# Down-projection of one layer: first pairs split in the up-projection, samples in two column tiles, last pairs tile by tile

### What does this kernel compute?

```python
mix = jnp.concatenate([attn, c], axis=-1) @ w_out
x = x + _rmsnorm(mix, g_post_mix)
h = _rmsnorm(x, g_pre_ffn)
u = h @ w_up                                   # 1024 -> 2 x 2816
u_ext = jnp.concatenate([ffn_hist, u], axis=1)
u = _causal_dwconv(u_ext, w_ffn_dw, b_ffn_dw)
gate, val = jnp.split(u, 2, axis=-1)
f = (jax.nn.silu(gate) * val) @ w_down         # 2816 -> 1024
x = x + _rmsnorm(f, g_post_ffn)
```

### What was edited?

The first two pairs of the down-projection are rounded and split by ScalarE, GpSimd and VectorE within the last two column tiles of the up-projection, in buffers of their own places; `wd` has four buffers in place of two, and TensorE goes on to the first pair when the banks that it needs are emptied. The order of the tiles within a pair, the banks, and the place of the transposes of the states (`states_to_rows`, now behind the third pair) change with it. The samples' tile is multiplied in plain float32 with each half of the contraction in a column tile of 64; VectorE adds the two halves, in the output projection too. In the last pair of the first half and the last two pairs of the second, TensorE finishes one token tile after the other, samples first. Behind the last matmuls VectorE alone scales and adds rows, where ScalarE and GpSimd had the left half.

```diff
+            def samples_down(nh, kk):
+                for k2 in range(2):
+                    ins = pe.matmul(y_banks[nh][4][64 * k2:64 * k2 + 64, :], fT[kk][:, k2, TP_:TOK],
+                                    wd[(11 * nh + kk) % 4][:, k2, :], start=(kk == 0), stop=(kk == 10))
+                return ins
...
             def down_pair(nh, kk):
-                slot, first, final = (11 * nh + kk) % 2, kk == 0, kk == 10
-                pe.wait_ge(s["wd_lo"], 11 * nh + kk + 1)
-                pe.wait_ge(s["ft_lo"], 11 * nh + kk + 1)
-                steps = [(k2, t) for t in range(TT) for k2 in range(2)] if final else [(k2, t) for k2 in range(2) for t in range(TT)]
-                for k2, t in steps:
...
+                down_ready(nh, kk)
+                for t in range(4):
...
+                    for k2 in range(2):
+                        down(nh, kk, k2, t)
...
+                samples_down(nh, kk).then_inc(s["dn_done"], 1)
+
+            def down_last(nh, pairs):
+                for kk in pairs:
+                    down_ready(nh, kk)
+                for t in XO:
+                    for kk in pairs:
+                        if t == 4:
+                            ins = samples_down(nh, kk)
+                        else:
+                            down(nh, kk, 0, t)
+                            ins = down(nh, kk, 1, t)
+                    ins.then_inc(s["y_done"], 1)
...
-            pe.wait_ge(s["ux_put"], 4 * FT_N)
-            for nh in range(2):
-                for kk in range(11):
-                    down_pair(nh, kk)
-                    if nh == 0 and kk == 0:
-                        states_to_rows()
+            pe.wait_ge(s["ux_put"], 4 * FT_N - 4)
+            for kk in range(10):
+                down_pair(0, kk)
+                if kk == 2:
+                    states_to_rows()
+            down_last(0, [10])
+            pe.wait_ge(s["ul_put"], 11)
+            for kk in range(9):
+                down_pair(1, kk)
+            down_last(1, [9, 10])
```

In the output projection (`mix_half`, TensorE) and its rows (`mix_rows`, VectorE):

```diff
+                if t == 4:
+                    for e in range(2):
+                        k = 2 * part + e
+                        for x in range(2):
+                            ins = pe.matmul(Z[nh][64 * x:64 * x + 64, :], mixT[:, 4 * x + k, TP_:TOK],
+                                            wo[:, 4 * x + k, nh * TP_:(nh + 1) * TP_], start=(k == 0), stop=(k == 3))
...
+                if t == 4:
+                    for nh in range(2):
+                        cols = slice(nh * TP_, (nh + 1) * TP_)
+                        dve.wait_ge(s["mo_done"], 2 * t + nh + 1)
+                        mo.then(dve.tensor_copy(upperM[0:m, :], Z[nh][64:64 + m, :]))
+                        dve.tensor_tensor(m4[0:m, cols], Z[nh][0:m, :], upperM[0:m, :], ALU.add).then_inc(s["m4_put"], 1)
```

ScalarE's splits (the waits of `split_pair` for its slot: before, `dn_done` from n = 2 on; now as shown), and VectorE's and GpSimd's:

```diff
+                if n == 0:
+                    act.wait_ge(s["wu_lo"], FT_N - 1)
+                elif n == 1:
+                    act.wait_ge(s["up_done"], 4 * FT_N - 4)
+                elif n == 12:
+                    act.wait_ge(s["y_done"], TT)
+                elif n >= 2:
+                    act.wait_ge(s["dn_done"], n - 1 if n < 12 else n - 2)
...
+                if f == FT_N - 2:
+                    split_pair(0, 0)
+                elif f == FT_N - 1:
+                    split_pair(0, 1)
                 put_up(f, 0)
...
+                if f == FT_N - 1:
+                    rest_pair(0)
+                    rest_pair(1)
                 dve.wait_ge(s["taps_put"], f + 1)
...
+                if f == FT_N - 1:
+                    rest_down(0)
+                    rest_down(1)
                 pool.wait_ge(s["ux_put"], 4 * f + 4)
```

The end of the rows:

```diff
-                if t:
-                    scale_left(t - 1)
-            scale_left(TT - 1)
...
+                dve.scalar_tensor_tensor(yo[0:m, t, 0:TP_], y0[0:m, t, :], r2[0:m, t:t + 1], x1[t][0:m, 0:TP_], ALU.mult, ALU.add)
                 dve.scalar_tensor_tensor(yo[0:m, t, cols], yo[0:m, t, cols], r2[0:m, t:t + 1], x1[t][0:m, cols],
-                                         ALU.mult, ALU.add).then_inc(s["yo_ready1"], 1)
+                                         ALU.mult, ALU.add).then_inc(s["yo_ready"], 1)
...
-                pool.tensor_tensor(yo[0:m, t, 0:TP_], yo[0:m, t, 0:TP_], x1[t][0:m, 0:TP_], ALU.add).then_inc(s["yo_ready0"], 1)
```

More of the change, by code:

```diff
@@ L191, in build_layer @@
         rowsF = home("rowsF", 44984, 2 * DFF)
[L192 to L196, removed]
+        wd = [home(f"wd{i}", (24576, 25600, 18432, 19456)[i], 2, TP_) for i in range(4)]
+        wdhi = [home(f"wdhi{i}", (10752, 14336)[i], 2, TP_, dt=F32R) for i in range(2)]
+        wdlo = [home(f"wdlo{i}", (11776, 15360)[i], 2, TP_, dt=F32R) for i in range(2)]
+        fThi = [home(f"fThi{i}", (12800, 16384)[i], 2, TOK, dt=F32R) for i in range(2)]
+        fTlo = [home(f"fTlo{i}", (30784, 4608)[i], 2, TOK, dt=F32R) for i in range(2)]
         y0 = home("y0", 0, TT, TP_)
         gFfn = home("gFfn", 2560, D)
-        yo = home("yo", 3584, TT, D)
+        yo = home("yo", 33024, TT, D)
+        y4 = home("y4", 3584, 2, TP_)
+        upper = home("upper", 6144, TP_)
+        m4 = home("m4", 26624, D)
+        upperM = home("upperM", 27648, TP_)
         junkY = home("junkY", 8704, TP_)
@@ L238, in build_layer @@
             xa_loaded xb_loaded  wpw_loaded gpost_loaded histf_loaded wo_loaded gffn_loaded
-            wu_full0 wu_full1 wd_full0 wd_full1
+            wu_full0 wu_full1 wd_full0 wd_full1 wd_full2 wd_full3
             stored_k stored_v stored_ks stored_cv stored_ffn stored_y
@@ L251, in build_layer @@
             pw_done pw_put hf_done hf_put
-            mo_done mo_sq mo_sum mo_rt t1_put x1_ready x1_sq x1_rt h2_ready h2_done h2_raw h2_hi h2_put
+            mo_done m4_put mo_sq mo_sum mo_rt t1_put x1_ready x1_sq x1_rt h2_ready h2_done h2_raw h2_hi h2_put
             wu_hi wu_lo up_done ux_put taps_put last_put g_conv g_sig cv_done ft_ready ul_done ul_put
             wd_hi wd_lo ft_hi ft_lo dn_done
-            y_done y_sq y_sum y_rt y_inv y0_put yo_left yo_ready0 yo_ready1""".split()
+            y_done y_sq y_sum y_rt y_inv y0_put y4_put yo_ready""".split()
         s = {n: sem(n) for n in names}
@@ L269, in build_layer @@
         wu_full = [s["wu_full0"], s["wu_full1"]]
-        wd_full = [s["wd_full0"], s["wd_full1"]]
+        wd_full = [s[f"wd_full{i}"] for i in range(4)]
         HEADS_AT = {4: 0, 5: 4}
@@ L407, in load_down @@
                 nh, kk = n // 11, n % 11
-                sp.dma_start(wd[:, n % 2, :, :], w_dn[:, 2 * kk:2 * kk + 2, nh * TP_:(nh + 1) * TP_]).then_inc(wd_full[n % 2], 16)
+                if n in (2, 3):
+                    sp.wait_ge(s["wu_lo"], FT_N)
+                elif n == 14:
+                    sp.wait_ge(s["y_done"], TT)
+                elif n >= 4:
+                    sp.wait_ge(s["dn_done"], n - 3 if n < 14 else n - 4)
+                sp.dma_start(wd[n % 4][:, :, :], w_dn[:, 2 * kk:2 * kk + 2, nh * TP_:(nh + 1) * TP_]).then_inc(wd_full[n % 4], 16)
             sp.wait_ge(s["h2_put"], 2 * TT)
@@ L412, in _ @@
             load_down(1)
-            sp.wait_ge(s["ft_ready"], FT_N)
-            sp.wait_ge(s["last_put"], FT_N)
-            sp.dma_start(gFfn[:, :], a["g_post_ffn"][0].partition_broadcast(P)).then_inc(s["gffn_loaded"], 16)
             for n in range(2, 22):
-                sp.wait_ge(s["wd_lo"], n - 1)
                 load_down(n)
+                if n == 3:
+                    sp.wait_ge(s["ft_ready"], FT_N)
+                    sp.wait_ge(s["last_put"], FT_N)
+                    sp.dma_start(gFfn[:, :], a["g_post_ffn"][0].partition_broadcast(P)).then_inc(s["gffn_loaded"], 16)
             sp.wait_ge(s["ul_put"], 11)
@@ L421, in _ @@
             sp.dma_start(a["ffn_s"][0].rearrange("b w n -> (b w) n"), rowsF[2:18, :]).then_inc(s["stored_ffn"], 16)
-            for t in range(TT):
-                sp.wait_ge(s["yo_ready0"], t + 1)
-                sp.wait_ge(s["yo_ready1"], t + 1)
+            for i, t in enumerate(XO):
+                sp.wait_ge(s["yo_ready"], i + 1)
                 dst = a["y_p"][0, t * P:(t + 1) * P, :] if t < 4 else a["y_s"].rearrange("b t n -> (b t) n")
@@ L438, in build_layer @@
         bank8 = [OB, SM, TB0, TB1, SC0, SC1, Z0, Z1]
-        y_banks = [[Z0, Z1, SC0, SC1, TB0], [TB1, OB, SM, Z0, Z1]]
+        y_banks = [[OB, SM, TB0, TB1, SC0], [Z0, Z1, SC1, OB, SM]]
         @block.tensor
@@ L697, in mix_half @@
                     pe.wait_ge(s["t1_put"], 2 * (t - 1) + nh + 1)
+                if t == 4:
[4 more added lines that the diff above has]
+                                            wo[:, 4 * x + k, nh * TP_:(nh + 1) * TP_], start=(k == 0), stop=(k == 3))
+                    if part:
+                        ins.then_inc(s["mo_done"], 1)
+                    return
                 for k in range(4 * part, 4 * part + 4):
@@ L865, in _, with down @@
                     up_group(f, n)
-            def down_pair(nh, kk):
```

(136 more changed lines are left out.)

### What does the profiler show before the change?

How to read it: one execution, slowest core, us unless ns; L and a number is a source line. 1 busy time by engine, 2 the same in 40 slices (tenths; PEclk the granted TensorE clock), 3 DMA queues, 4 the chain that set the end, 5 groups by cost and what they waited for, 6 DMA issues and landing times.

```text
span 1159.3 us, 19670 instructions
## 1 busy us (share of the span) xinstructions
PE 976.0 (84%) x7564; PEld 728.1 (63%) x7564; DVE 661.5 (57%) x915; ACT 446.2 (38%) x890; POOL 465.8 (40%) x413
## 2 busy tenths in 40 slices
PE   2498899787878796857979888999999995999995
PEld 1356665353544354535545558999999994777773
DVE  0759584636545467664461336888888886313214
ACT  1315665666576443424231213333333332134323
POOL 1002846748393522350000325456545652133443
PEclk9799899888889798987988898999999998899998
DMA  9679998979797774996934211322232221022232
GB/s 331 218 247 290 313 299 284 323 233 329 257 328 252 265 236 134 320 370 206 326 86 133 86 37 37 99 84 73 75 109 73 73 73 39 35 86 78 73 87 82
DMA packets 155208, 205.21 MB, mean 177 GB/s; under 512 B 10097, under 2 KB 75634, under 8 KB 155072
## 3 DMA queue, kind: packets, MB, share of 16 engines
q1 hardware_dynamic: 154619, 202.33, 52.8%
q10 hardware_dynamic: 495, 1.62, 0.5%
HBM read 198.59 MB, written 5.68 MB: 176 GB/s over the span
## 4 chain that ended last, share of the span: by engine, by line
PE 60%; DVE 14%; POOL 12%; ACT 8%; issue 3%; DMA 2%; POOLq 0%; SPq 0%; DVEq 0%; ACTq 0%
POOL conv L1691 10%; PE tp L839 6%; PE z L839 6%; PE sc L839 5%; PE z L880 5%; PE z L699 5%; PE ob L839 3%; PE sm L839 3%; PE sc L880 3%; PE tp L880 3%; PE z L589 3%; PE sc L511 2%; PE ob L565 2%; PE z L602 2%; DMA wk<-in_w_in 2%
## 5 line engine op out<-in xcount | busy, mean ns | idle before, releaser
L1691 POOL TENSOR_TENSOR conv<-conv,prod 128x576 f32<-128x576 f32 x120 | 170.4, 1420 | 106.2 <-ACT prod L1024 91.1
L1319 DVE STREAM_TRANSPOSE kT<-kN 128x2048 f32<-128x2048 f32 x64 | 145.4, 2296 | 27.8 <-PE sc L511 15.2
L1728 POOL TENSOR_TENSOR wulo<-wu,wuhi 128x2048 fp32r<-128x2048 f32 x22 | 102.5, 4659 | 23.9 <-ACT wuhi L1139 23.9
L1023 ACT ACTIVATE prod<-glu,consts 128x512 f32<-128x512 f32 x124 | 88.9, 717 | 47.8 <-POOL conv L1691 44.7
L1763 POOL TENSOR_TENSOR wdlo<-wd,wdhi 128x1024 fp32r<-128x1024 f32 x22 | 57.4, 2610 | 107.0 <-ACT wdhi L1256 107.0
L1634 DVE TENSOR_TENSOR cvo<-cvo,sg 128x576 f32<-128x576 f32 x22 | 89.3, 4059 | 0.0
L1612 DVE TENSOR_TENSOR fTlo<-fT,fThi 128x1152 fp32r<-128x1152 f32 x22 | 29.8, 1357 | 103.4 <-ACT fThi L1255 99.2
L565 PE MATMUL ob<-vN,pT 128*32 128x128 f32 x2048 | 75.1, 295 | 15.4 <-DMA vN<-in_cache_v 15.4
L602 PE MATMUL z<-hT,wz 128*128 128x512 f32 x192 | 87.7, 613 | 0.0
L565 PEld LDWEIGHTS ob<-vN,pT 128*32 128x32 f32 x2048 | 62.4, 142 | 30.4 <-DMA vN<-in_cache_v 16.8
L511 PE MATMUL sc<-kT,qS 128*32 128x256 f32 x1024 | 70.9, 424 | 5.4 <-DVE kT L1319 5.4
(11 more groups left out here) (297 smaller groups left out, 2569.9 us busy)
## 6 DMA issues: line engine op xcount, KB each, us to landing
kN<-in_cache_k SPq DMA_DIRECT2D x256, 256.0 KB, 4.4
vN<-in_cache_v SPq DMA_DIRECT2D x256, 256.0 KB, 4.0
wu<-in_w_up SPq DMA_DIRECT2D x44, 512.0 KB, 4.6
wd<-in_w_down SPq DMA_DIRECT2D x22, 512.0 KB, 3.6
wz<-in_w_in SPq DMA_DIRECT2D x20, 512.0 KB, 6.4
wo<-in_w_out SPq DMA_DIRECT2D x1, 4096.0 KB, 14.1
wq<-in_w_in SPq DMA_DIRECT2D x1, 2048.0 KB, 15.1
wk<-in_w_in SPq DMA_DIRECT2D x1, 2048.0 KB, 19.8
```

The source lines that it names most:

```text
L1023: act.activation(dst[:, 0:TP_], glu[:, i, j:j + TP_], ACT.Copy, scale=w_cv[:, i, j:j + 1])
L1319: dve.transpose(kT[:, u % 4, :, :].rearrange("p c (i k) -> p i c k", i=4), kN[:, c % 3, :, :].rearrange("p i (c k) -> p i c k", k=32)).the ...
L1691: ins = pool.tensor_tensor(conv[:, i, :], conv[:, i, :], prod[:, n % 2, :], ALU.add).then_inc(s["prod_used"], 1)
L1728: pool.tensor_tensor(wulo[f % 2][:, :, :], wu[f % 2][:, :, :, :].rearrange("p k u n -> p k (u n)"), wuhi[f % 2][:, :, :].bitcast(F32), ALU ...
```

### How long did it take before?

| | before |
|---|---|
| median of 3 runs (lowest to highest) | 1159.12 us (1158.74 to 1160.27) |
| profiled execution, its own time | 1161.09 us |
| its span in the profile | 1159.3 us |
| granted TensorE clock, mean of the span | 0.922 |
| TensorE matmuls busy (PE) | 976.0 us, 84% |
| VectorE busy (DVE) | 661.5 us, 57% |
| ScalarE busy (ACT) | 446.2 us, 38% |
| GpSimd busy (POOL) | 465.8 us, 40% |

### What was expected?

The prediction took TensorE to bound the kernel. Its terms, -14.7, -3, -8, -5.5, +5.3 and -4 us, were summed to -30, so 1129 us, range 1120 to 1141.

### Faster or slower?

Change in run time: -2.4%.

The changed kernel takes 1132.99 us (median of 4 runs, 1131.83 to 1134.61) against 1159.69 us before on the same chip (4 runs, 1158.74 to 1165.19): the ratio is 0.976, 95% interval 0.973 to 0.979. The spans of the two profiled executions, 1159.3 and 1131.4 us, differ by 27.9 us.

| stretch | before, us | after, us | difference |
|---|---|---|---|
| start to the samples' output projection | 669.86 | 670.39 | +0.53 |
| from there to the end of the up-projection | 301.26 | 294.95 | -6.31 |
| TensorE standing still ahead of the first down pair | 14.66 | 0 | -14.66 |
| first to last matmul of the down-projection (starts) | 159.57 | 159.38 | -0.19 |
| start of the last matmul to the end | 13.95 | 6.68 | -7.27 |

The account below looks back on a forecast made before the run.

Parts of the forecast that it names:

- The wait is owed to the splits: Ahead of the first down pair: splitting two pairs during the last up-projection tiles removes TensorE's wait, -14.7 us.
- The clock returns 3 us: First down pair: without the wait before it, its slow matmuls run at full rate again, -3 us.
- the new wait ahead of the last two pairs: Before the last two down pairs: TensorE idles until the last split, which waits for a freed slot, +5.3 us.
- the way to a slower kernel: Whole kernel: column tiles don't overlap, clock falls behind new waits, pairs wait for splits; about 1165 us, chance of slower 0.02.
- Column tiles save 8 us on the pairs: Down pairs: samples in two overlapping full-precision column tiles take about 1.0 us a pair, not 1.37; -8 us over 22.
- The samples' output projection gives 5.5 us: Samples' output projection: its 13.88 us halve, VectorE's adding of the halves gives 1.4 back, -5.5 us.
- The end is 4 us shorter: Behind the last matmul: tile by tile and without GpSimd's adds, some 13.5 us become 9.5, -4 us.

### Why was the prediction right, and where it was not?

The forecast was 1129 us in a range of 1120 to 1141; 1132.99 us was measured, 2.4% less than before. The main cause, in which the prediction was right, is that TensorE no longer stands still for 14.7 us between up- and down-projection: the changed kernel goes from one to the other without a gap, and the two profiles differ by 14.7 us there. With the first two pairs' splits alone put back behind the up-projection, a wait of 10.3 us returned and the kernel took 1142.0 us, 0.9845 of the time before in place of 0.976.

- **The wait is owed to the splits.** The size was right, the reason was not whole. The prediction put all 14.7 us down to the splits. Ahead of its first subtraction VectorE waited 4.2 us for a load (`gFfn`) that only later work needed; in the changed kernel it waits for it only behind its twelfth subtraction. So 10.3 us are the splits'; the other 4.4 fit the load's 4.2, which no run tested alone.
- **The clock returns 3 us.** This step failed. The 3 us were there before: twelve matmuls behind the old wait took 5.46 us (2.90 and 2.56) against 2.74. The first pair runs at full clock now, but the new wait ahead of the last two pairs is followed by the half clock: granted 0.50 for 4 us, eight samples' instructions in 3.68 us instead of 1.87, and 24 prompt matmuls in 6.62 instead of 5.67 (5.44 and 0.23 for the change back from plain float32), 2.8 us together. With only one pair left for the end, TensorE did not stand still and the clock stayed at 1.00. The prediction counted this wait at 5.3 us (the rows that it named, from ScalarE's rounding to the end of GpSimd's split, give 4.8; measured 5.1) but not the half clock behind it, which it named only as part of the way to a slower kernel. The Trainium skill, "TensorE: Matmul & The Clock Gate", section "What's actually happening", tells of these two clock levels, with the lower one after idle time; this case's windows agree, with 0.50 behind the wait and 1.00 without it.
- **Column tiles save 8 us on the pairs.** The mechanism was right, the size too large. The two tiles overlap: with all four instructions in one tile a pair's samples took 1.86 us, with two tiles 1.01. But going from rounded to plain float32 instructions and back costs about 0.4 us a pair, so that the samples take 1.24 us and not 1.0, against 1.37 before. A whole pair took 6.68 us in place of 6.85, so 22 pairs save some 4 us, not 8. The profiles leave 5 for them: from its first to its last matmul the down-projection took 0.2 us less, of which the old half clock gave 3, and the new wait and half clock took 7.9.
- **The samples' output projection gives 5.5 us.** Right: 13.88 us became 7.02, TensorE's waits for VectorE's rows grew from 8.1 to 9.3 us with the adding of the halves, and the stretch from the projection to the end of the up-projection lost 6.3 us. The Trainium skill, "TensorEngine Tiling (Array Packing)", section "Theoretical Speedup", gives up to 2x where one dimension is 64 or less; the two times show 1.98x.
- **The end is 4 us shorter.** Right in kind, too small: 7.3 us. With ScalarE and GpSimd back on the left half of the rows and nothing else changed, the end grew by 2.1 us. The other 5 are left for the order of the tiles, above all for finishing two pairs tile by tile: the tiles then end 2.7 us apart, in which VectorE finishes one tile's rows before the next one's. The kernel before did so with the last pair alone, samples last; what the samples' new place brings was not measured by itself. These 5 us are not all gain: with one pair in place of two in the changed kernel, the end grew by 5.9 us, but the wait of 5.1 and the half clock went, and the profiled execution was 1.6 us shorter from the samples' output projection on.

The errors partly cancel: 3 us of clock and some 3 of the pairs did not come, while 3 more came at the end. That the time lies so near the forecast is in part luck.

### What carries over to other kernels?

In these kernels each wait of TensorE ahead of a down pair (5.1, 10.3 and 14.7 us) cost its length and 1.5 to 3 us of half clock behind it; whoever moves such a wait should count both at the new place. Before giving a wait to the engine named last, look at what that engine did before: here some 4 of 14.7 us went with a load that VectorE waited for earlier in program order than its data was needed. Spacing the last tiles so that the rows keep up is worth only what the wait for more prepared pairs doesn't take back.

### What did the runs show of the hardware?

From float32r to plain float32 matmuls and back TensorE lost about 0.4 us in each pair (1.24 us for 0.85 of overlapped work in two column tiles, 2.12 for 1.71 in one), while in the kernel before 64- and 128-column float32r tiles alternated at a steady pace (3.43 us for each 15).

The half clock did not last equally long: behind 10.3 us of standing still, with the first splits put back, six matmuls had it (2.90 us, the next six 1.41); behind the 14.7 us of the kernel before the first dozen did (2.90 and 2.56 us).

VectorE's additions of single columns took 1.17 to 1.19 us in the kernel before while GpSimd added rows, and the one of 1.19 ended with GpSimd's instruction; in the changed kernel, without GpSimd's additions, they took 0.15 to 0.16. The Trainium skill, "SBUF — State Buffer", section "Who interferes with whom", says that a VectorE instruction with two SBUF inputs contends with a GpSimd instruction that reads SBUF; the traces agree (1.19 against 0.16 us).
